# Four of the attention branch's products behind the gated linear unit, and y's products one gate earlier

## The diff under test

Four of the "a" products now stand before the gated linear unit and four behind it. The y products stand behind gates 11 to 14; the first copy into `y` waits for the last qk, because `y` lies where `q` lay. The eight sigmoids of the first eight gates, which were four behind gate 14 and four behind gate 15, all stand behind gate 15. The weights are laid out in the new order. On ScalarE, the y GELU of the last gate and its sigmoids no longer alternate.

```diff
-W_U, W_K, W_Q, W_V, W_GATE, W_A1, W_GLU, W_A2 = 0, 4, 5, 9, 10, 26, 29, 31
+W_U, W_K, W_Q, W_V, W_GATE, W_A1, W_GLU, W_A2 = 0, 4, 5, 9, 10, 26, 28, 30
-HALF_A = 6
+HALF_A = 4
...
-Y_GATE = QK_GATE + 5
+Y_GATE = QK_GATE + 4
...
                     j = u - Y_UNIT
+                    if j == 0:
+                        wait_side(sp, ("qk", NCK - 1))
                     wait_side_out(sp, ("y", j))
...
-                    if n >= 2 * KD - 2:
-                        for i in range(KD // 2):
-                            sigmoid((n - 2 * KD + 2) * KD // 2 + i)
+                    if n == 2 * KD - 1:
+                        for i in range(KD):
+                            sigmoid(i)
```

## The computation

```python
def s5_mixer(u, ...):
    ...
    y = jax.nn.gelu(y.reshape(bsz, s, SSM_WIDTH)).astype(u.dtype)
    return y * jax.nn.sigmoid(y @ w_glu + b_glu)

def reference(x, ...):
        h = rms_norm(x, norm_mix[l])
        z = h @ w_in[l]
        q, k, v, u, g = jnp.split(z, splits, axis=-1)
        branch_a = window_attention(q, k, v, attn_sinks[l], bias) @ w_attn_branch[l]
        branch_b = s5_mixer(u, ...) @ w_ssm_branch[l]
        g_a, g_b = jnp.split(jax.nn.sigmoid(g), N_BRANCHES, axis=-1)
        x = x + (g_a * branch_a + g_b * branch_b) @ w_out[l]
        h = rms_norm(x, norm_ffn[l])
        x = x + conv_ffn(h, w_up[l], conv_w[l], conv_b[l], w_down[l])
    return rms_norm(x, norm_final)
```

## Where the time went without the edit

| what | value |
|---|---|
| measured time, median | 519.67 us |
| time of the profiled execution | 519.45 us |
| its span, slowest core | 517.6 us |
| TensorE matmul busy | 473.7 us (92%) |
| VectorE, ScalarE busy | 388.8 us (75%), 297.7 us (58%) |
| granted TensorE clock of the cores | 0.954 to 0.971 |
| first matmul of a0, of glu0, of b0 | 251.28, 260.05, 269.46 us |
| issue to landing, the three `first_order` copies | 2.8, 2.7, 2.3 us |
| ScalarE table load, one | 1.28 us |

### Its profile

How to read it: one execution, slowest core, us unless ns; L and a number is a source line. 1 busy time by engine, 2 the same in 40 slices (tenths; PEclk the granted TensorE clock), 3 DMA queues, 4 the chain that set the end, 5 groups by cost and what they waited for, 6 DMA issues and landing times.

```text
span 517.6 us, 9009 instructions; the slowest of 8 cores (510.4 to 517.6 us)
## 1 busy us (share of the span) xinstructions
PE 473.7 (92%) x3553; PEld 449.4 (87%) x3553; DVE 388.8 (75%) x667; ACT 297.7 (58%) x508; POOL 71.6 (14%) x77
## 2 busy tenths in 40 slices
PE   7999989946999967999998999989999999999992
PEld 6888968835999966989988899989999999999991
DVE  2678985896799699873368789998888888755435
ACT  4775836622432992678955566686666665534330
POOL 2000036662895000000000000000000000010002
PEclk8899989986999997999997999989999999999997
DMA  8999472310342331453283455536555555455612
GB/s 227 330 329 333 152 221 58 107 41 0 102 144 82 126 127 46 158 153 102 64 260 148 163 188 175 170 124 198 167 200 172 196 171 197 167 199 168 185 58 81
DMA packets 31297, 81.37 MB, mean 157 GB/s; under 512 B 9048, under 2 KB 12920, under 8 KB 31128
## 3 DMA queue, kind: packets, MB, share of 16 engines
q1 hardware_dynamic: 28240, 79.30, 47.5%
q10 hardware_dynamic: 3016, 1.51, 1.2%
HBM read 77.90 MB, written 1.44 MB: 153 GB/s over the span
## 4 chain that ended last, share of the span: by engine, by line
PE 76%; DMA 10%; DVE 7%; issue 3%; ACT 3%; SPq 0%; DVEq 0%
PE ps L601 22%; PE ps L603 22%; PE ps L602 22%; DMA unit_raw<-in_xpt 4%; DMA x_ext<-in_xe 3%; PE ps L658 2%; DMA wu_raw<-in_wu 2%; PE ps L675 1%; PE ps L710 1%; DVE state_in_blocks L1377 1%; PE ps L667 1%; DMA unit_raw<-in_wu 1%; ACT unit_hi L827 1%; PE ps L711 1%; DMA stage<-in_xn 1%
## 5 line engine op out<-in xcount | busy, mean ns | idle before, releaser
L1226 DVE TENSOR_TENSOR unit_lo<-unit_raw,unit_hi 128x1024 fp32r<-128x1024 f32 (+1 forms) x108 | 130.9, 1216 | 36.8 <-ACT unit_hi L827 36.0
L827 ACT ACTIVATE unit_hi<-unit_raw 128x1024 fp32r<-128x1024 f32 (+1 forms) x121 | 126.5, 1046 | 30.0 <-DMA unit_raw<-in_wu 19.3
L601 PE MATMUL ps<-h2n_hi,unit_hi 128*128 128x258 f32 x304 | 86.9, 286 | 2.4 <-issue 2.4
L603 PE MATMUL ps<-h2n_hi,unit_lo 128*128 128x258 f32 x304 | 86.6, 285 | 0.0
L602 PE MATMUL ps<-h2n_lo,unit_hi 128*128 128x258 f32 x304 | 86.2, 284 | 0.0
L601 PE MATMUL ps<-h_hi,unit_hi 128*128 128x260 f32 (+2 forms) x224 | 66.5, 297 | 8.2 <-issue 8.2
L603 PE MATMUL ps<-h_hi,unit_lo 128*128 128x260 f32 (+2 forms) x224 | 64.8, 289 | 0.0
L602 PE MATMUL ps<-h_lo,unit_hi 128*128 128x260 f32 (+2 forms) x224 | 64.6, 288 | 0.0
L601 PEld LDWEIGHTS ps<-h2n_hi,unit_hi 128*128 128x128 f32 x304 | 58.0, 191 | 2.6 <-issue 2.6
L602 PEld LDWEIGHTS ps<-h2n_lo,unit_hi 128*128 128x128 f32 x304 | 57.9, 191 | 0.0
L603 PEld LDWEIGHTS ps<-h2n_hi,unit_lo 128*128 128x128 f32 x304 | 57.7, 190 | 0.0
(11 more groups left out here) (313 smaller groups left out, 1075.7 us busy)
## 6 DMA issues: line engine op xcount, KB each, us to landing
unit_raw<-in_wu SPq DMA_DIRECT2D x106, 512.0 KB, 3.4
stage<-in_xn SPq DMA_DIRECT2D x17, 512.0 KB, 14.5
unit_raw<-in_xpt SPq DMA_DIRECT2D x14, 512.0 KB, 11.9
wu_raw<-in_wu SPq DMA_DIRECT2D x4, 512.0 KB, 9.1
x_ext<-in_xe SPq DMA_DIRECT2D x1, 1536.0 KB, 13.9
x<-in_xe SPq DMA_DIRECT2D x1, 1040.0 KB, 8.8
out<-x ACTq DMA_DIRECT2D x5, 128.0 KB, 1.9
u_steps<-u_feature SPq DMA_DIRECT2D x16, 32.5 KB, 2.5
```

Of the source, the lines that this page charges most:

```text
L601: mm(out, lh, rh, start=first, stop=False)
L603: return mm(out, ll, rh, start=False, stop=last)
L827: return nc.scalar.activation(out, in_, func, **kw)
L1226: tt(slot_lo[b][:, c, :], slot_raw[b][:, c, :], f(slot_hi[b][:, c, :]), ALU.subtract).then_inc(unit_ready[b], 1)
```

## Measured

The edit cost 1.5% of the run time.

The changed kernel takes 527.51 us (median of 4 runs, 526.05 to 528.6) against 519.79 us for the kernel before on the same chip (4 runs). The ratio is 1.0153, with a 95% interval of 1.0129 to 1.0177: slower by 1.5%. The prediction was 517.7 us. In some executions some cores run at a lower granted clock (0.92 or less) and take longer; the ratios leave such executions out.

What follows compares the result with a forecast made beforehand. TensorE was taken to bound the kernel; 2.9 us gained around the gated linear unit and "out", less 0.9 us for the wait ahead of y0, made 2 us saved: 517.7 us, likely between 516.0 and 520.2.

Steps and rivals of the forecast that it cites:

- the wait ahead of the first y product: At y0 behind gate 11: the `first_order` copies land late, a new TensorE wait of about 1 us, 0.9 in the sum.
- gain of 2.9 us: From the glu chain to the start of "out": 4.4 us saved, shrunk by VectorE to about 2.5 to 3.
- when glu can start: Behind four a products: these end at 257.1 us, VectorE's work follows, and glu starts near 258.2 us.
- the chain behind it: From first glu_y to last `ybr_lo`: 9.1 us long, ending near 269.2 us instead of 273.6.
- the new wait for `y_lo`: Ahead of glu on TensorE: `y_hi` comes near 256.5 us, and the new wait is about 1 us.
- The `ybr_lo` wait of 2.5 us: Between the gates and "out": four a products behind glu keep TensorE busy until 269.8 us, so it goes.
- VectorE would owe 1.9 us more: At the start of "out": two more drains and one more `unit_lo` than before, 0.8 + 1.1 us.
- gain of 4.4 us: At the start of "out": saving from the earlier glu chain, before VectorE's extra work shrinks it.
- saving table loads on ScalarE changes nothing by itself: On ScalarE: the table loads saved lie off the path; no saving was counted for them.

## Looking back

### Why the prediction was wrong

**The main cause: two costs of about the same size, and next to no gain.** The changed kernel lost 7.7 us (ratio 1.0153). The first cost is the wait ahead of the first y product and the lower clock behind it: 4.2 us, for with the three copies within `first_order` issued one gate earlier the kernel took 522.39 us, ratio 1.0072. The second is the split of the a products into four and four, once y's products stand a gate earlier: 5.0 us by the ratios, for with the early copies and six a products ahead of glu the kernel took 516.98 us, ratio 0.9976. The prediction had put the first at 0.9 us and had expected a gain of 2.9 us from all the rest; without the first cost the rest of the change still lost 0.7%, 3.7 us.

**A term missed in size: the wait ahead of the first y product.** The prediction found that y0, behind gate 11, would come before the three copies within `first_order` have landed, and priced it at the wait alone, about 1 us. The wait was there (1.1 us on core 7, 2.0 on the slowest), but the granted clock fell behind it to 0.66 for 10 us, and on core 7 the two together cost 4.3 us. With the copies issued one gate earlier the clock stayed at 1.00 there. With y's products moved by themselves, in the kernel before, the ratio was 1.0071; there two of the eight cores kept their clock behind the same wait and lost 1.4 us, and the other six 2.9 to 4.5 us. The term was mis-sized by about 3 us.

The Trainium skill, "TensorE: Matmul & The Clock Gate", Part 1, says that the throttled state at 1.2 GHz is the default, and that activity releases it to 2.4 GHz. The granted clock of core 7 agrees with two levels: 0.50 in the 5 us behind the wait ahead of y0 (y's products moved alone), and 1.00 where the wait was absent.

**The step that failed: when glu can start, and with it the gain of 2.9 us.** The prediction had glu start 6.9 us behind the first a product (a0) and the chain behind it, up to the last `ybr_lo`, end 4.4 us sooner than before. On core 7 glu started 9.3 us behind a0, and the last `ybr_lo` ended 22.0 us behind a0 where it had ended 22.3 us behind it before: 0.3 us sooner, not 4.4. The prediction kept ScalarE's work behind gate 15 at its old distance from a0, and so put `y_hi` near 256.5 us and the new wait for `y_lo` at about 1 us. But before the change the last y product (y3) ran on TensorE between gate 15 and a0, and ScalarE drained the gate 2.4 us before a0 started (248.89 and 251.28) and could begin its sigmoids. With y a gate earlier a0 follows gate 15 at once. On core 7 a0 starts at 255.02 and the gate's drain only at 255.22, and then come a table load (1.28 us), eight sigmoids (2.59 us), two weight units and three more sigmoids before `y_hi` at 262.25. The four a products ahead of glu are over well before that, and TensorE waits 3.4 us. With the sigmoids spread out the wait was 2.1 us and the kernel 2.2 us faster; what was left was VectorE's own order. With six a products ahead glu started at the same 9.3 us behind a0, but two more products filled the time and the wait was 0.5 us. The Trainium skill, "ScalarE: Activation LUTs", section "What ACT_TABLE_LOAD costs", gives about 1283 ns for a table load, and the 1.28 us of the trace agrees.

**What was right, and why it paid nothing.** The `ybr_lo` wait of 2.5 us did go, with four a products behind glu. The forecast that VectorE would owe 1.9 us more, for two drains and one `unit_lo`, was right as well: from the last `ybr_lo` to the last `merged_lo` it needs 16.5 to 16.6 us with six a products ahead, on all eight cores, and 18.4 us with four ahead and the load of x moved out of the way. But there was no gain of 4.4 us for it to eat into.

**A wait that the prediction did not have.** The load of the residual x (1040 KB) stands in the DMA queue right ahead of the weight unit of the last two b products, before the change as after it. That unit can be loaded only when a slot comes free. Before, that was after the last glu product, and it was issued 14.8 us behind a0 (core 7). Now two of the a products behind glu have to end first, and it was issued 19.7 us behind a0 and took 7.20 us to land. VectorE then idled 1.4 us for it (1.9 us with the copies early), and the waits for `merged_lo`, behind this and VectorE's own extra work, grew from 1.2 to 3.3 us, with the clock at 0.50 behind them. With x four units later, on top of the early copies, the cores whose mean granted clock was above 0.94 were 2.8 us (+- 0.9) faster.

**The parts do not add.** The four-and-four split alone, in the kernel before, cost 0.5 us (+- 0.6). On top of the moved y products, with the copies early, it cost 0.96% of the time, 5.0 us (5.4 us by the medians, 522.39 against 516.98 us on one chip). So it is the split together with y's new place and the row of sigmoids that makes `y_lo` late. How much of these 5.0 us belongs to each wait and how much to the clock behind it is not separated; the runs that mend one of them gained 2.2 and 2.8 us.

The forecast that saving table loads on ScalarE changes nothing by itself fits the runs, but no run tested it by itself: with early copies and six a products ahead, two table loads fewer than before, the ratio was 0.9976 (0.9959 to 0.9993), a gain of about 0.2% to be shared with the earlier y.

### What to carry to other kernels

Price a new wait of the bounding engine with the clock that follows it: here 1.1 us of waiting cost 1.4 us on a core whose clock held and up to 4.5 us on one whose clock fell, so a product moved ahead of its operand's landing is dear even when the wait looks small. When a filler product is moved out of a gap, ask which other engine used that gap; here it was ScalarE's head start on the gate's drain and sigmoids. And a large load placed by its index in a queue moves against the products when their order changes, so look at when the unit right behind it can be issued.

### What the runs showed that I had not expected

- The granted clock of TensorE fell after a wait of only 1.1 us ahead of y0, with small side products on both sides of it (0.66 in the next 10 us on core 7). The wait of 1.2 us for `merged_lo` in the kernel before was followed by full products, and the clock stayed at 1.00.
- The length of a wait alone does not tell whether the clock falls. In the kernel with y's products moved alone it stayed at 1.00 on cores 5 and 6 behind the wait ahead of y0 (1.2 and 1.1 us). In the changed kernel with the copies early it stayed at 1.00 on cores 1, 3 and 6 even behind the 3.4 us for `y_lo`, and from the first glu product to the first b product these took 11.8 us, the other cores 13.2 to 14.2 us.
- The wait on three DMAs issued from ScalarE's queue is shown as "issue" and not as a DMA; issuing them earlier made it go.
- A unit of 512 KB, which lands in a median of 4.1 us in the changed kernel, took 7.20 us behind the x load of 1040 KB in the same queue.
